# A mixture-of-experts router whose logits come out by token, with fewer ranking operations and a reordered VectorE queue

### Which function is being tuned?

```python
def moe_ffn(x, w_router, b_router, w_gate, w_up, w_down):
    ...
    s = jax.nn.sigmoid((xt @ w_router).astype(jnp.float32))
    biased = s + b_router.astype(jnp.float32)
    grp_score = lax.top_k(biased.reshape(n, N_EXPERT_GROUPS, EXPERTS_PER_GROUP), TOP_K)[0].sum(-1)
    grp = jnp.argmax(grp_score, axis=-1)
    in_grp = (jnp.arange(N_EXPERTS) // EXPERTS_PER_GROUP)[None, :] == grp[:, None]
    _, top_e = lax.top_k(jnp.where(in_grp, biased, NEG), TOP_K)
    w = jnp.take_along_axis(s, top_e, axis=-1)
    w = w / jnp.sum(w, axis=-1, keepdims=True)
    ...

def second_block(...):
    for i in range(DEPTH):
        ...
        x = layer_norm(DN_ALPHA * x + h, ln_g[i, 0], ln_b[i, 0])
        f = moe_ffn(x, moe_w_router, moe_b_router, moe_w_gate[i], moe_w_up[i], moe_w_down[i])
        x = layer_norm(DN_ALPHA * x + f, ln_g[i, 1], ln_b[i, 1])
```

### What was edited?

The router's matmuls take `h` as the stationary operand and the router's weights as the moving one, so that logits come out with tokens on partitions, and sigmoid reads them where they lie. Sigmoid's table is loaded by ScalarE inside the norm. Turning `h` by tokens follows all router matmuls, into other banks (`token_banks`), and 22 warming matmuls become 5. In `beats` a predicated copy takes the place of a subtraction, a product and a sum, and two further operations of the ranking are fused. On VectorE the first token split moves behind the ranking, the second behind the one-hot rows, and the group's number and the gates behind the gather's splits; the one-hot rows subtract a base that is worked out beside the count. The norm's transposes go token tile by token tile, each behind its own half of the normalising operations (VectorE's likewise signal tile by tile).

```diff
@@ -478,6 +478,7 @@
         y_l = slots_x[:, :, 1].rearrange("p b k s -> p b (k s)")
         gather_banks = [psd_of(0), psd_of(1), psd_of(2), psd_of(3), psa_of(2), psa_of(3)]
         gather_blocks = [slice(0, 3), slice(3, BLOCKS)]
+        token_banks = [psd_of(1), psd_of(2), psa_of(0), psa_of(3)]
         scatter_banks = [psd_of(2), psd_of(3), psa_of(0), psa_of(2)]
 
 
...
@@ -788,9 +789,10 @@
                 act.activation(tok_rstd, tok_rstd, ACT.Exp, scale=-0.5).then_inc(tok_rstd_ready, 1)
                 act.wait_ge(shift_ready, seen.more(shift_ready))
                 for tt in range(TT):
-                    ins = act.activation(normal(tt, 1), z(tt, 1), ACT.Identity, scale=tok_rstd[:, tt:tt + 1],
-                                         bias=tok_shift[:, tt:tt + 1])
-                ins.then_inc(second_normal, 1)
+                    act.activation(normal(tt, 1), z(tt, 1), ACT.Identity, scale=tok_rstd[:, tt:tt + 1],
+                                   bias=tok_shift[:, tt:tt + 1]).then_inc(second_normal, 1)
+                if i % 2 == 0:
+                    act.preload_act_table(ACT.Sigmoid)
 
                 def scale_and_shift(pair_of):
                     act.wait_ge(turned, seen.more(turned, 2))
...
@@ -885,12 +887,9 @@
                                        ACT.Copy).then_inc(moe_out_hi, 1)
 
                 moe_ring.extend(moe_raws(ring[0] % SLOTS)[3:])
+                act.wait_ge(logits_out, seen.more(logits_out))
+                act.activation(r_s, psd[:, 0, 0:TT * NE], ACT.Sigmoid).then_inc(scores_ready, 1)
                 tokens_hi(0)
-                act.wait_ge(logits_out, seen.more(logits_out))
-                act.activation(logits_t[0:NE, :], psd[0:NE, 0, 0:T], ACT.Copy).then_inc(logits_copied, 1)
-                act.preload_act_table(ACT.Sigmoid)
-                act.wait_ge(logits_turned, seen.more(logits_turned))
-                act.activation(r_s, psd[:, 2, 0:TT * NE], ACT.Sigmoid).then_inc(scores_ready, 1)
                 tokens_hi(1)
                 act.preload_act_table(ACT.Silu)
                 for k in range(KD):
...
@@ -1167,9 +1166,8 @@
                 dve.scalar_tensor_tensor(tok_shift, tok_mv[:, :, 0], -1.0, tok_rstd, ALU.mult,
                                          ALU.mult).then_inc(shift_ready, 1)
                 for tt in range(TT):
-                    ins = dve.tensor_scalar(normal(tt, 0), z(tt, 0), tok_mv[:, tt, 0:1], tok_rstd[:, tt:tt + 1],
-                                            ALU.subtract, ALU.mult)
-                ins.then_inc(first_normal, 1)
+                    dve.tensor_scalar(normal(tt, 0), z(tt, 0), tok_mv[:, tt, 0:1], tok_rstd[:, tt:tt + 1],
+                                      ALU.subtract, ALU.mult).then_inc(first_normal, 1)
                 g, b = small("ln_g"), small("ln_b")
                 for pair_of in (0, 2):
                     dve.wait_ge(turned, seen.more(turned))
...
@@ -1577,15 +1575,12 @@
                     return v.broadcast_to([P, n_x, EG, EG])
                 full = slice(0, n_x * EG * EG)
                 gt, ge = (t[:, full].rearrange("p (x j i) -> p x j i", j=EG, i=EG) for t in (r_gt, r_ge))
-                dve.tensor_tensor(gt, at(score, False), at(score, True), ALU.is_gt)
-                step(dve.tensor_tensor(ge, at(score, False), at(score, True), ALU.is_ge))
-                step(dve.tensor_tensor(r_ge[:, full], r_ge[:, full], r_gt[:, full], ALU.subtract))
-                lower = const("lower").unsqueeze(1).broadcast_to([P, n_x, EG * EG])
-                g3 = r_ge[:, full].rearrange("p (x m) -> p x m", m=EG * EG)
-                step(dve.tensor_tensor(g3, g3, lower, ALU.mult))
-                step(dve.tensor_tensor(r_gt[:, full], r_gt[:, full], r_ge[:, full], ALU.add))
-                step(dve.tensor_reduce(r_rank[:, 0:n_x * EG],
-                                       r_gt[:, full].rearrange("p (x i) -> p x i", i=EG), AX.X, ALU.add))
+                dve.tensor_tensor(ge, at(score, False), at(score, True), ALU.is_ge)
+                step(dve.tensor_tensor(gt, at(score, False), at(score, True), ALU.is_gt))
+                lower = const("lower").bitcast(I32).unsqueeze(1).broadcast_to([P, n_x, EG * EG])
+                gt3, ge3 = (t[:, full].rearrange("p (x m) -> p x m", m=EG * EG) for t in (r_gt, r_ge))
+                step(dve.copy_predicated(gt3, lower, ge3))
+                step(dve.tensor_reduce(rank, r_gt[:, full].rearrange("p (x i) -> p x i", i=EG), AX.X, ALU.add))
 
             def moe(last):
                 by_token = "p (a e) -> p a e"
...
@@ -1626,35 +1621,40 @@
                                           ALU.subtract).then_inc(moe_out_lo, 1)
 
                 moe_ring.extend(moe_raws(ring[0] % SLOTS)[3:])
-                tokens_lo(0)
                 dve.wait_ge(scores_ready, seen.more(scores_ready))
                 bias = small("b_router").unsqueeze(1).broadcast_to([P, TT, NE])
                 step(dve.tensor_tensor(r_b.rearrange(by_token, a=TT), r_s.rearrange(by_token, a=TT), bias, ALU.add))
-                beats(r_b, TT * NE, TT * NE // EG)
-                step(dve.tensor_scalar(r_sel, r_rank, 2.0, None, ALU.is_lt))
-                step(dve.tensor_tensor(r_tmp, r_b, r_sel, ALU.mult))
+                beats(r_b, TT * NE // EG, r_rank)
+                step(dve.scalar_tensor_tensor(r_tmp, r_rank, 2.0, r_b, ALU.is_lt, ALU.mult))
                 step(dve.tensor_reduce(r_grp, r_tmp.rearrange(x_e, e=EG), AX.X, ALU.add))
-                beats(r_grp, TT * EG, TT)
-                step(dve.tensor_scalar(r_win, r_rank[:, 0:TT * EG], 1.0, None, ALU.is_lt))
+                beats(r_grp, TT, r_group_rank)
+                step(dve.tensor_scalar(r_win, r_group_rank, 1.0, None, ALU.is_lt))
                 dve.sem_inc(group_won, 1)
-                step(tokens_lo(1))
+                step(dve.tensor_tensor(r_based, r_win, const("tile_base"), ALU.mult))
+                dve.tensor_reduce(r_base, r_based.rearrange(by_token, a=TT), AX.X, ALU.add)
+                step(tokens_lo(0))
 
                 dve.wait_ge(ranked, seen.more(ranked))
                 rank = psa[:, 1, 0:TT * EG]
                 step(dve.scalar_tensor_tensor(r_over, rank, float(P), const("tile_over"), ALU.is_ge, ALU.mult))
-                step(dve.tensor_tensor(r_slot, rank, const("tile_base"), ALU.add))
-                step(dve.tensor_tensor(r_slot, r_slot, r_over, ALU.add))
+                step(dve.tensor_tensor(r_slot, rank, r_over, ALU.add))
                 step(dve.tensor_tensor(r_slot, r_slot, r_win, ALU.mult))
                 step(dve.tensor_reduce(r_at, r_slot.rearrange(by_token, a=TT), AX.X, ALU.add))
                 dve.wait_ge(ids_ready, seen.more(ids_ready))
                 for tt in range(TT):
-                    ins = dve.tensor_scalar(one_hot[:, tt, :], slot_ids, r_at[:, tt:tt + 1], None, ALU.is_equal)
+                    ins = dve.tensor_scalar(one_hot[:, tt, :], slot_ids, r_base[:, tt:tt + 1], r_at[:, tt:tt + 1],
+                                            ALU.subtract, ALU.is_equal)
                 ins.then_inc(slots_known, 1)
-
+                tokens_lo(1).then_inc(tokens_known, 1)
+
+                for k in range(KD):
+                    for part in range(2):
+                        slots(k, part)
                 step(dve.scalar_tensor_tensor(r_big, psa[:, 1, TT * EG:TT * EG + EG], float(P), const("group"),
                                               ALU.is_gt, ALU.mult))
                 step(dve.tensor_reduce(r_which, r_big, AX.X, ALU.add))
                 dve.tensor_copy(which_group, r_which).then_inc(group_known, 1)
+                step(dve.tensor_scalar(r_sel, r_rank, 2.0, None, ALU.is_lt))
                 step(dve.tensor_tensor(r_sel.rearrange(x_e, e=EG), r_sel.rearrange(x_e, e=EG),
                                        r_win.unsqueeze(2).broadcast_to([P, TT * EG, EG]), ALU.mult))
                 step(dve.tensor_tensor(r_sel, r_sel, r_s, ALU.mult))
...
@@ -1662,9 +1662,6 @@
                 step(dve.reciprocal(r_den, r_den))
                 dve.tensor_tensor(r_tmp.rearrange(by_token, a=TT), r_sel.rearrange(by_token, a=TT),
                                   r_den.unsqueeze(2).broadcast_to([P, TT, NE]), ALU.mult).then_inc(gates_ready, 1)
-                for k in range(KD):
-                    for part in range(2):
-                        slots(k, part)
                 dve.wait_ge(gates_out, seen.more(gates_out))
                 step(dve.tensor_reduce(slot_gates, psd[:, 3, 0:BLOCKS * NE].rearrange("p (b g e) -> p b e g", g=EG, e=EG),
                                        AX.X, ALU.add))
...
@@ -1956,13 +1953,13 @@
             def token_norm(banks):
                 keep_warm(12, banks[3])
                 for half, ready in enumerate((first_normal, second_normal)):
-                    pe.wait_ge(ready, seen.more(ready))
-                    for pair_of in (2 * half, 2 * half + 1):
-                        for k in (2 * pair_of, 2 * pair_of + 1):
```

(55 more changed lines are left out.)

### Where does the old version spend its time?

The page is one execution under the profiler, slowest core; times in us unless marked ns, Lnnn a source line. Parts: engine busy times, 40 slices in busy tenths (PEclk is TensorE's granted clock), DMA queues, the critical chain, the costliest instruction groups (busy, mean ns, idle before and its releaser), DMA issues.

```text
span 2056.0 us, 37012 instructions
## 1 busy us (share of the span) xinstructions
PE 2012.9 (98%) x14540; PEld 1868.5 (91%) x14540; DVE 1390.8 (68%) x1722; ACT 1066.7 (52%) x1359; POOL 23.1 (1%) x31
## 2 busy tenths in 40 slices
PE   9999999999999999999999999899999999999998
PEld 8999999899999999999899999788888788988887
DVE  6555866665557555776665557675798777567986
ACT  5444545454447444545444446435677554546774
POOL 0000000000000000000000000000000010000000
PEclk9999999999999999999999999999999999999999
DMA  8555554355554655565346555352699643037992
GB/s 293 181 182 182 177 191 158 118 166 182 180 182 159 201 180 183 169 196 177 102 153 193 180 186 185 103 164 106 232 365 364 242 139 128 1 144 273 365 366 101
DMA packets 89663, 388.07 MB, mean 189 GB/s; under 512 B 10096, under 2 KB 10096, under 8 KB 74832
## 3 DMA queue, kind: packets, MB, share of 16 engines
q1 hardware_dynamic: 88992, 383.87, 54.7%
q0 software_dynamic: 560, 2.67, 0.3%
HBM read 385.45 MB, written 1.05 MB: 188 GB/s over the span
## 4 chain that ended last, share of the span: by engine, by line
PE 90%; DVE 5%; ACT 2%; issue 2%; DVEq 1%; ACTq 0%
PE psa L1880 59%; PE psd L1880 19%; PE psa L2469 1%; PE psa L2158 1%; PE psd L2052 1%; DVE w_lo L1127 1%; DVEq L1112 1%; PE psa L1929 1%; PE psd L2478 0%; PE psd L2097 0%; DVE w_lo L1122 0%; PE psd L1922 0%; PE psa L2071 0%; DVE x_lo L1140 0%; PE psa L2097 0%
## 5 line engine op out<-in xcount | busy, mean ns | idle before, releaser
L1127 DVE TENSOR_TENSOR w_lo<-raw,w_hi 128x1024 fp32r<-128x1024 f32 x500 | 593.4, 1229 | 130.5 <-ACT w_hi L742 128.0
L1880 PE MATMUL psa<-x_hi,w_hi 128*128 128x256 f32 x1664 | 476.8, 287 | 11.9 <-DVE x_lo L1140 5.3
L1880 PE MATMUL psa<-x_lo,w_hi 128*128 128x256 f32 x1664 | 472.4, 284 | 0.0
L1880 PE MATMUL psa<-x_hi,w_lo 128*128 128x256 f32 x1664 | 472.2, 284 | 0.0
L742 ACT ACTIVATE w_hi<-raw 128x1024 fp32r<-128x1024 f32 x250 | 263.1, 1052 | 293.9 <-PE psa L1880 284.8
L1880 PEld LDWEIGHTS psa<-x_hi,w_hi 128*128 128x128 f32 x1664 | 320.5, 193 | 16.7 <-DVE x_lo L1140 7.5
L1880 PEld LDWEIGHTS psa<-x_lo,w_hi 128*128 128x128 f32 x1664 | 320.6, 193 | 0.3
L1880 PEld LDWEIGHTS psa<-x_hi,w_lo 128*128 128x128 f32 x1664 | 320.6, 193 | 0.0
L1880 PE MATMUL psa<-y_hi,w_hi 128*128 128x256 f32 x1008 | 285.0, 283 | 3.5 <-DVE y_lo L1254 2.0
L1880 PE MATMUL psa<-y_hi,w_lo 128*128 128x256 f32 x1008 | 285.1, 283 | 0.0
L1880 PE MATMUL psa<-y_lo,w_hi 128*128 128x256 f32 x1008 | 284.9, 283 | 0.0
(11 more groups left out here) (412 smaller groups left out, 3486.9 us busy)
## 6 DMA issues: line engine op xcount, KB each, us to landing
raw<-weights SPq DMA_DIRECT2D x500, 512.0 KB, 4.8
raw<-weights SPq DMA_DIRECT2D x60, 1024.0 KB, 5.0
raw_y<-weights SPq DMA_DIRECT2D x36, 1024.0 KB, 5.2
x<-weights SPq DMA_DIRECT2D x18, 1024.0 KB, 4.9
h<-x_in SPq DMA_DIRECT2D x1, 1024.0 KB, 5.1
result<-h SPq DMA_DIRECT2D x2, 512.0 KB, 2.9
sml<-smalls POOLq DMA_DIRECT2D x1, 831.0 KB, 10.6
cst<-consts POOLq DMA_DIRECT2D x1, 751.5 KB, 8.0
```

What stands on the lines that cost most here:

```text
L1127: dve.tensor_tensor(w_lo[:, s, c], raw[:, s, c], w_hi[:, s, c], ALU.subtract).then_inc(lo_done, 1)
L1880: ins = pe.matmul(out, lhs, rhs, start=first and n == 0, stop=last and n == 2, skip_group_check=True)
```

### How fast was the old version?

| | |
|---|---|
| time, median of 3 runs | 2057.76 us (2055.94 to 2059.06) |
| time of the profiled execution | 2057.76 us |
| its span in the trace | 2056.0 us |
| TensorE matmul busy | 2012.9 us (98%) |
| VectorE busy | 1390.8 us (68%) |
| ScalarE busy | 1066.7 us (52%) |
| chain that ended last: TensorE, VectorE, ScalarE | 90%, 5%, 2% |
| granted TensorE clock, mean | 0.996 of full speed |

### Did it help?

Run time stayed within half a per cent, down by 0.31%.

The changed kernel took 2052.88 us as a median of 15 runs (2047.35 to 2055.21); the kernel before took 2058.91 us beside it (2054.99 to 2062.03). The ratio is 0.9969, with a 95% interval from 0.9961 to 0.9977: 6.4 us less, between 4.7 and 8.0 us.

A forecast was written before the change was run, and what follows sets the result against it. One serial chain, run once in each of two expert layers, bounds the kernel where the change acts; about 3.2 us saved per layer, 6.4 us in all, perhaps 0.2 us more from norms, gives 2051.5 us, range 2048.6 to 2056.0.

The forecast's parts named there:

- What bounds the ranking's start: Router stage: VectorE's weight split becomes the limit; ranking starts near 1434.15 instead of 1436.20, a gain of 2.05 us.
- the copy, the turn and the table load leave the chain: Router, logits to scores: all three leave the chain; the load goes to ScalarE's 1.15 us wait before its scaling.
- forecast delay of ScalarE's scaling: Norm, ScalarE: the table load, moved into the wait before the scaling, delays that scaling by about 0.15 us.
- The router matmuls: TensorE: sixteen with 16 moving columns cost about 3.4 us; with no token transposes between, logits are out near 1432.6.
- Ranking: VectorE in the router: 17 small operations fall to 12, at 0.24 us each; about 1.2 us go.
- Behind the ranking: VectorE, ranking to gather: one slot operation leaves, two small ones come in, token split stays; about 0.1 us back.
- The other norms: Norms turned tile by tile may add a gain of 0.2 us.
- The clock: Strongest way to end slower: TensorE idles about 2 us before the gather, clock halves, time near 2071 us; slower 0.07.
- the 10 us a layer: Gather at half clock: some 10 of the 15.25 us up to the gates' matmuls would cost as much again.

### Why was the prediction right about the time, and where it was not?

The cause of the measured 6.4 us is the router stage, shorter by 3.25 us in each of two layers (19.64 to 16.39 us from the norm's first moments to the first gather matmul): the ranking starts 2.12 us earlier, takes 1.32 us less, and 0.19 us come back behind it. The forecast was 3.2 us for each layer, and 2051.5 us in all; it lies 1.4 us below the measured 2052.88 us, and 1.15 us of that is the base, whose median was 2057.76 us over the three runs known then and is 2058.91 us over 15. Point by point:

- **What bounds the ranking's start.** The prediction said that VectorE's weight split, not the scores, would come last, and that ranking would start 2.05 us earlier. It starts 2.12 us earlier (9.86 us behind the moments instead of 11.98 us). With the split moved behind the ranking, the start moved to 8.92 us, where the sigmoid ends: that shows the bound.
- **The step that failed: "the copy, the turn and the table load leave the chain".** Copy and turn did; the table load only changed its place on it. Its forecast delay of ScalarE's scaling against the kernel before, 0.15 us, came out at 0.17 us (the scaling begins 4.68 us behind the moments instead of 4.51 us). What the prediction did not see is that the norm's transposes, now done tile by tile, would let it begin sooner: with the load put back into the router, ahead of the wait for the logits, it began at 4.08 us, and the stage got 0.41 us shorter. The old layout, copy, turn and load together cost only 0.62 us more than the change.
- **The router matmuls.** Forecast 3.4 us, measured 3.75 us; with the token transposes gone from between them, the logits were forecast 1.66 us earlier and were out 1.38 us earlier. The miss cost nothing, since the scores lay 0.97 us ahead of VectorE.
- **What it gave no price of its own.** Eight token transposes had stood between the router matmuls. Put back there, in a kernel with the old way to the scores, they delayed the ranking by 1.13 us, to 11.61 us. The remaining 11.98 - 11.61 = 0.37 us are what no such run took away; they fit the norm turned tile by tile, whose transposes on the chain went from 1.97 to 1.53 us in that run. So 2.12 = 0.37 + 1.13 + 0.62, in this order of putting back. In another order the parts differ: in the changed kernel the scores have 0.97 us to spare, so the same transposes put back alone would delay the ranking by about 0.2 us (an estimate, 1.13 - 0.97).
- **What was not tried.** All these runs keep VectorE's new order. In the kernel before, the first token split (1.28 us) stood ahead of the ranking and cost nothing, as VectorE waited 1.00 us for the scores even behind it. With the weight split ending last that wait is gone, so left there it would delay the ranking by 1.2 us or more; this is an estimate from these times, and no run put it back.
- **Ranking.** Forecast 1.2 us for five operations fewer; with the old ranking alone put back the stage grew by 1.32 us. A predicated copy on 128x128 elements took 0.30 us, as each of the three operations that it replaced did.
- **Behind the ranking.** Forecast 0.1 us back, measured 0.19 us: from the win of a group, the ranking's last operation, to the gather it took 3.72 us instead of 3.53 us. The one-hot rows, which now subtract a base, took 1.15 us instead of 1.03 us. 2.12 + 1.32 - 0.19 = 3.25.
- **The other norms.** Forecast 0.2 us; in the two profiled executions the stretches that begin at the norms behind the two expert stages lost 0.21 and 0.45 us. On the chain, these norms' transposes went from 0.67 to 0.45 us and from 1.11 to 0.67 us. Another 0.44 us between the second gather and the last norm has no shown cause.
- **The clock.** The prediction feared a fall after some 2 us in which TensorE idles ahead of the gather. It idled 0.66 us there, as in the kernel before (0.63 us), yet a fall came, earlier and while TensorE was busy: the granted clock was at its lower level for 3 to 4 us in both routers. It cost nothing, since VectorE was the chain there and the clock was back ahead of the gather. Without the warming matmuls the gather began at half the clock and took 11.05 us instead of 9.62 us, as the clock came back within it; the 10 us a layer that the prediction gave for a whole gather at half the clock did not occur.

### What carries over to other kernels?

When several steps ahead of a join get shorter, ask what else the join waits for: here another engine's queue ended last, and layout and table load were worth 0.62 us of 2.12 us. Moving independent matmuls out of the middle of a producer was worth 1.13 us where that producer was the chain, and would be worth little where it has time to spare: at a join the price of a part depends on what else is in place, so say beside which other parts it was put back. Filling another engine's wait with a table load is free only as long as that wait stays; the same change shortened it. Read each part over a stage that begins and ends at the same instructions, since whole times of one kernel differ by more than such a part.

### What did the runs show of the hardware?

The granted clock of the changed kernel in windows of 2 us (columns: window, length, busy us and instructions of PE, PEld, DVE, ACT and POOL, clock, DMA share, GB/s):

```profile
1434.00:1436.00 2.00, 2.00 (x21) 2.00 (x21) 1.61 (x2) 1.52 (x4) 0.00 (x0) 1.00 0.98 414
1436.00:1438.00 2.00, 2.00 (x12) 2.00 (x11) 1.90 (x6) 1.66 (x3) 0.00 (x0) 0.50 1.05 438
1438.00:1440.00 2.00, 2.00 (x10) 0.97 (x8) 1.62 (x11) 1.73 (x3) 0.00 (x0) 0.65 1.01 418
1440.00:1442.00 2.00, 2.00 (x15) 1.17 (x14) 1.83 (x7) 0.26 (x1) 0.00 (x0) 1.00 1.01 426
```

In the first router it fell to 0.50, the 1.2 GHz level, while TensorE is shown busy without a gap, behind 3.75 us of matmuls with 16 moving columns and within the token transposes. In the kernel before it stayed at 1.00 there, and with logits by expert and the same transposes behind them it also stayed at 1.00 in both layers. But neither the matmuls nor the transposes settle it: with the old ranking put back, with the table load back in the router and with VectorE's weight split moved behind the gates it fell in one layer of the two. With logits by expert and half of the transposes between the router matmuls it fell in both, later, within the warming matmuls ahead of the gather: in the first layer TensorE had no matmul from 1440 to 1441 us, and the clock was 0.50 from 1444 to 1446 us. What settles it no run here shows.

A table load took 1.28 us, and the next ScalarE operation began 0.02 us behind its end. The Trainium skill, ScalarE: Activation LUTs, What ACT_TABLE_LOAD costs, gives about 1283 ns for a load and about 1380 ns more for a drain; the first agrees, no wait like the second shows here, and the measurement decides.
